# Halving a transformer's last down projection by tokens, with its weights kept resident, and running one norm two steps per matmul group

### What is the reference?

```python
for i in range(DEPTH):          # DEPTH = 2, D_MODEL = 1024, D_FF = 2816
    ...
    # mixer 0: Fourier mixing; mixer 1: neighbourhood attention
    xp = xp + gt_mp * _rmsnorm(mp, g[1])
    xs = xs + gt_ms * _rmsnorm(ms, g[1])
    fp = _rmsnorm(xp, g[2]) * (1.0 + sc_fp) + sh_fp
    fs = _rmsnorm(xs, g[2]) * (1.0 + sc_fs) + sh_fs
    xp = xp + gt_fp * _rmsnorm(_swiglu(fp, ffn_w_gate[i], ffn_w_up[i], ffn_w_down[i]), g[3])
    xs = xs + gt_fs * _rmsnorm(_swiglu(fs, ffn_w_gate[i], ffn_w_up[i], ffn_w_down[i]), g[3])

def _swiglu(h, w_gate, w_up, w_down):
    return (jax.nn.silu(h @ w_gate) * (h @ w_up)) @ w_down

def _rmsnorm(x, g):
    y = x * lax.rsqrt(jnp.mean(x * x, axis=-1, keepdims=True) + EPS)
    return y * g
```

### What does the change do?

Three things are changed. The norm s.1 runs two of its 22 steps in each of p.1's 16 down groups, instead of one. The down stage of s.1 is run twice through all eight dc, first for tokens 0 to 255, then for 256 to 511, in matmuls of 256 columns; for that its eight weight tiles stay resident: the ring wdx grows from 4 to 6 tiles, the two new ones on memory that the p.1 down output held, so that their loads (dc 6 and 7) wait for the last use of block 0 of that. The final norm is split with it: the tail of the first half is interleaved with the second half's matmuls, the outputs of the first half leave in 4 transfers and those of the second in 8.

```diff
-        wdx = ring("wdx", [sb("wdx%d" % i, O_ACT + 22528 + 5632 * i, (NFC, 128)) for i in range(4)])
+        wdx = ring("wdx", [sb("wdx%d" % i, O_ACT + 22528 + 5632 * i if i < 4 else O_A + 5632 * (i - 4), (NFC, 128))
+                           for i in range(6)])
...
         def down_ring(stg_, dc):
-            return (wdx, "wdx") if stg_ == "s.1" and 2 <= dc < 6 else (wd, "wd")
+            return (wdx, "wdx") if stg_ == "s.1" and dc >= 2 else (wd, "wd")
...
+            def last_down():          # TensorE
+                prior = None
+                for half in range(2):
+                    for dc in range(8):
+                        nd = ("dw", "s.1", dc)
+                        r, pre = down_ring("s.1", dc)
+                        wt = r.tile(nd) if half else r.take(nd)
+                        n = ("m", "s.1", dc, half)
+                        b = open_in(psum, n)
+                        pe.wait_ge(*landed(r, pre, nd))
+                        for fc in range(NFC):
+                            if dc + half == 0 and (fc == 0 or fc > 17):
+                                pe.wait_ge(*PROD.of(("s.1", max(fc, 17), 0)))
+                            m = pe.matmul(b[:, 0:256], lhsT=wt[:, fc], rhs=act_t["s.1"][:, fc, half_cols(half)],
+                                          start=fc == 0, stop=fc == NFC - 1)
+                        m.then_inc(*MM.up(n))
+                        if prior:
+                            post_stat("s.1", *prior)
+                        prior = (dc, half)
+                post_stat("s.1", 7, 1)
...
             bg6 = norm("s.1")         # the same on TensorE, ScalarE and VectorE
-            ffn_down("p.1", lambda: next(bg6, None))
+            ffn_down("p.1", lambda: twice(bg6))
             for _ in bg6:
                 pass
             bg7 = norm("p.e")
             ffn_up("s.1", lambda: next(bg7, None))
             for _ in bg7:
                 pass
-            ffn_down("s.1", lambda: None)
-            for _ in norm("s.e"):
-                pass
+            last_down()
...
+            for dc in range(8):       # ScalarE
+                evac_m("s.1", dc, 0)
+            evac_m("s.1", 0, 1)
+            rstd_of(("s.1", "post", 0))
+            for dc in range(1, 8):
+                evac_m("s.1", dc, 1)
+            rstd_of(("s.1", "post", 1))
...
+            def last_down():          # VectorE
+                for dc in range(8):
+                    add_square("s.1", dc, 0)
+                dve.wait_ge(*DVEC.of((1, 1, "g", 1)))
+                for dc in range(8):
+                    add_square("s.1", dc, 1)
+                    last_tail(0, dc)
+                for c in range(8):
+                    last_tail(1, c)
...
             for dc in range(4, 8):    # GpSimd's queue
+                if dc == 6:
+                    pool.wait_ge(*XUP.of(("p.1", 0, 7)))
                 load_down("s.1", dc)
...
+            for i in range(4):        # SyncE's queue
+                sp.wait_ge(*XUP.of(("s.1", 0, 2 * i + 1)))
+                sp.dma_start(out=ys[:, 2 * i:2 * i + 2, 0:256], in_=Xso[:, 2 * i:2 * i + 2, 0:256]).then_inc(
+                    *OUT.up(("s", 0, i), 16))
             for c in range(8):
-                sp.wait_ge(*XUP.of(("s.1", 0, c)))
-                sp.dma_start(out=yT_out["s"][:, c * 512:(c + 1) * 512], in_=Xso[:, c]).then_inc(*OUT.up(("s", c), 16))
+                sp.wait_ge(*XUP.of(("s.1", 1, c)))
+                sp.dma_start(out=ys[:, c, 256:512], in_=Xso[:, c, 256:512]).then_inc(*OUT.up(("s", 1, c), 16))
```

More of the change, by code:

```diff
@@ L126, in emit @@
         for name in list(SIGS) + ["w8_%d" % i for i in range(4)] + ["wd_%d" % i for i in range(2)] + ["wx_%d" % i for i in range(4)] + \
-                ["wdx_%d" % i for i in range(4)] + ["wm_%d" % i for i in range(12)] + \
+                ["wdx_%d" % i for i in range(6)] + ["wm_%d" % i for i in range(12)] + \
                 ["stage_%d" % i for i in range(16)] + ["l_xp%d" % i for i in range(8)] + ["l_d%d" % i for i in range(4)] + ["bm_%d" % i for i in range(4)] + \
@@ L285, in pre_ring, with post_width, half_cols @@
             return ot if blk else st
+        def post_width(stg_, blk):
+            return 256 if stg_ == "s.1" else width(stg_[0], blk)
+        def half_cols(half):
+            return slice(256 * half, 256 * half + 256)
         def post_ring(blk):
@@ L438, in post_stat @@
                 x = (stg_, "post", blk)
-                w = width(stg_[0], blk)
+                w = post_width(stg_, blk)
                 first = summed(stg_) or 0
@@ L990, in rstd_of @@
                 n = ("st",) + x
-                w = width(x[0][0], x[2])
+                w = post_width(x[0], x[2]) if x[1] == "post" else width(x[0][0], x[2])
                 t = rst.take(x)[:, 0:w]
@@ L1067, in evac_m @@
                 x = (stg_, "post", blk, oc)
-                w = width(stg_[0], blk)
+                w = post_width(stg_, blk)
+                m = msb_t["s", 0][:, oc, half_cols(blk)] if stg_ == "s.1" else msb_t[stg_[0], blk][:, oc]
                 if oc == 0 and summed(stg_):
@@ L1078, in evac_m @@
                 act.activation(out=t, in_=psum.tile(n)[:, 0:w], func=AF.Square).then_inc(*SQ.up(x))
-                act.activation(out=msb_t[stg_[0], blk][:, oc], in_=psum.tile(n)[:, 0:w], func=AF.Copy).then_inc(
+                act.activation(out=m, in_=psum.tile(n)[:, 0:w], func=AF.Copy).then_inc(
                     *MSB.up((stg_, oc, blk)))
@@ L1574, in first_tables, with last_tail @@
                                       scalar1=dvv(0, 0, 0)[:, c:c + 1], scalar2=None, op0=ALU.mult).then_inc(*CAP.up(c))
+            def last_tail(half, c):
+                x = ("s.1", "post", half)
+                n = x + (c,)
+                if c == 0:
+                    dve.wait_ge(*RSTD.of(x))
+                    dve.wait_ge(*MSB.of(("s.1", 7, half)))
+                t = tn.take(n)[:, 0:256]
+                ev = tn.before(n)
+                if ev:
+                    dve.wait_ge(*ev)
+                dve.tensor_tensor(out=t, in0=msb_t["s", 0][:, c, half_cols(half)], in1=rst.tile(x)[:, 0:256],
+                                  op=ALU.mult).then_inc(*TN.up(n))
+                if c == 7:
+                    rst.ended(x, TN, n)
+                dve.wait_ge(*TN.of(n))
+                dve.scalar_tensor_tensor(out=Xso[:, c, half_cols(half)], in0=t, scalar=gate_vec("s.1")[:, c:c + 1],
+                                         in1=Xso[:, c, half_cols(half)], op0=ALU.mult, op1=ALU.add).then_inc(
+                    *XUP.up(("s.1", half, c)))
+                tn.ended(n, XUP, ("s.1", half, c))
+            def last_down():
[7 more added lines that the diff above has]
+                    last_tail(1, c)
             def shift_tables():
@@ L2151, in sp_program @@
                                  in_=Xp[:, blk, 2 * i:2 * i + 2]).then_inc(*OUT.up(("p", blk, i), 16))
+            ys = yT_out["s"].rearrange("p (c t) -> p c t", c=8)
+            for i in range(4):
+                sp.wait_ge(*XUP.of(("s.1", 0, 2 * i + 1)))
+                sp.dma_start(out=ys[:, 2 * i:2 * i + 2, 0:256], in_=Xso[:, 2 * i:2 * i + 2, 0:256]).then_inc(
+                    *OUT.up(("s", 0, i), 16))
             for c in range(8):
-                sp.wait_ge(*XUP.of(("s.1", 0, c)))
-                sp.dma_start(out=yT_out["s"][:, c * 512:(c + 1) * 512], in_=Xso[:, c]).then_inc(*OUT.up(("s", c), 16))
-            sp.wait_ge(*OUT.of(("s", 7)))
+                sp.wait_ge(*XUP.of(("s.1", 1, c)))
+                sp.dma_start(out=ys[:, c, 256:512], in_=Xso[:, c, 256:512]).then_inc(*OUT.up(("s", 1, c), 16))
+            sp.wait_ge(*OUT.of(("s", 1, 7)))
             for tc in (3, 4, 5, 6, 7):
```

### What does the profiler show before the change?

The page is one execution under the profiler, slowest core; times in us unless marked ns, Lnnn a source line. Parts: engine busy times, 40 slices in busy tenths (PEclk is TensorE's granted clock), DMA queues, the critical chain, the costliest instruction groups (busy, mean ns, idle before and its releaser), DMA issues.

```text
span 1281.5 us, 21875 instructions; the slowest of 8 cores (1269.1 to 1281.5 us)
## 1 busy us (share of the span) xinstructions
PE 1187.0 (93%) x7239; PEld 602.6 (47%) x7359; DVE 577.2 (45%) x973; ACT 580.2 (45%) x1068; POOL 153.8 (12%) x272
## 2 busy tenths in 40 slices
PE   2898998999999999999989999999999999989994
PEld 1643444455544555555545544644434444434442
DVE  2536354454353564211654333936566533328114
ACT  2466653523544554112587646855545224343121
POOL 5000043110001011101000000011110000101100
PEclk9898999999999999999999999999999999989998
DMA  9997559786467478835645544558554343938991
GB/s 209 172 171 170 116 89 198 154 157 160 81 119 131 92 131 136 158 56 106 134 102 128 123 85 72 94 102 146 96 100 76 59 88 72 172 65 140 170 232 66
DMA packets 49114, 157.96 MB, mean 123 GB/s; under 512 B 5968, under 2 KB 12272, under 8 KB 48752
## 3 DMA queue, kind: packets, MB, share of 16 engines
q0 software_dynamic: 35760, 127.97, 58.0%
q1 hardware_dynamic: 13248, 28.58, 6.5%
HBM read 265.62 MB, written 14.68 MB: 219 GB/s over the span
## 4 chain that ended last, share of the span: by engine, by line
PE 80%; DMA 6%; issue 5%; ACT 5%; DVE 4%; POOL 0%; DVEq 0%; ACTq 0%; POOLq 0%; SPq 0%
PE ps L490 35%; PE ps L529 18%; PE ps L554 5%; PE ps L715 5%; PE ps L576 2%; PE ps L732 2%; DMA wm<-adaW 2%; PE ps L668 2%; DVE tn L1454 2%; DMA wd<-dW 1%; DMA w<-guW 1%; PE ps L431 1%; PE ps L647 1%; ACT pT_s L1336 1%; PE ps L689 1%
## 5 line engine op out<-in xcount | busy, mean ns | idle before, releaser
L490 PE MATMUL ps<-hT_p,w 128*128 128x512 bf16 x1305 | 304.1, 383 | 13.1 <-DMA w<-guW 3.9
L490 PEld LDWEIGHTS ps<-hT_p,w 128*128 128x128 bf16 x1344 | 126.7, 98 | 170.3 <-issue 31.3
L490 PE MATMUL ps<-hT_s,w 128*128 128x512 bf16 (+1 forms) x862 | 164.5, 344 | 5.5 <-ACT hT_s L1017 2.6
L529 PE MATMUL ps<-act_p,wd 128*128 128x512 bf16 x688 | 153.9, 379 | 0.9
L1103 ACT ACTIVATE sg<-ps 128x512 f32<-128x512 f32 (+1 forms) x110 | 61.0, 558 | 195.5 <-PE ps L490 186.9
L1078 ACT ACTIVATE sq<-ps 128x512 bf16<-128x512 f32 x100 | 57.1, 571 | 180.2 <-PE ps L529 140.9
L490 PEld LDWEIGHTS ps<-hT_s,w 128*128 128x128 bf16 x880 | 85.7, 98 | 77.5 <-issue 9.6
L1553 DVE TENSOR_TENSOR acc<-acc,sq 128x512 f32<-128x512 f32 (+1 forms) x59 | 39.4, 668 | 174.1 <-ACT sq L1078 174.1
L529 PEld LDWEIGHTS ps<-act_p,wd 128*128 128x128 bf16 x704 | 68.4, 98 | 81.2 <-issue 1.2
L1336 ACT ACTIVATE pT_s<-ps 128x512 bf16<-128x512 f32 x112 | 63.3, 597 | 55.2 <-DVE ps L1827 34.2
L1526 DVE TENSOR_TENSOR act_s<-sg,ps 128x512 bf16<-128x512 f32 (+1 forms) x66 | 40.1, 608 | 104.5 <-PE ps L490 94.8
(11 more groups left out here) (182 smaller groups left out, 1649.6 us busy)
## 6 DMA issues: line engine op xcount, KB each, us to landing
w<-guW POOLq DMA_DIRECT2D x75, 512.0 KB, 7.4
wd<-dW POOLq DMA_DIRECT2D x28, 704.0 KB, 8.3
w<-adaW POOLq DMA_DIRECT2D x28, 512.0 KB, 6.9
wm<-adaW POOLq DMA_DIRECT2D x20, 512.0 KB, 37.5
stage<-xtok_s SPq DMA_DIRECT2D x16, 512.0 KB, 8.9
w<-qkW POOLq DMA_DIRECT2D x16, 512.0 KB, 5.5
bm<-BM POOLq DMA_DIRECT2D x16, 384.0 KB, 7.3
wx<-guW POOLq DMA_DIRECT2D x11, 512.0 KB, 13.0
```

Of the source, the lines that this page charges most:

```text
L490: m = pe.matmul(b[:, 0:w], lhsT=wt[:, half, dc], rhs=hT_t[g, blk][:, dc], start=dc == 0, stop=dc == 7)
L529: m = pe.matmul(b[:, 0:w], lhsT=wt[:, fc], rhs=act_t[stg_][:, fc, cols(g, blk)], start=fc == 0, stop=fc == NFC - 1)
```

### How fast was the old version?

| | |
|---|---|
| time, median of 3 runs | 1283.93 us |
| time of the profiled execution | 1283.08 us |
| its span, slowest core (all cores: 1269.1 to 1281.5) | 1281.5 us |
| TensorE busy | 1187.0 us (93%) |
| VectorE busy / ScalarE busy | 577.2 us / 580.2 us |
| share of the chain that ended last: TensorE / DMA / issue / ScalarE / VectorE | 80% / 6% / 5% / 5% / 4% |
| bytes moved by DMA on the core | 157.96 MB, mean 123 GB/s |

### What was expected?

TensorE was taken to bound the kernel except at the p.1 to s.1 gate/up border and the end; 6.3 + 4.3 + 0.9 - 1.2 - 0.5 = 9.8 us gained, so 1274.1 us, range 1271.0 to 1278.0.

### Did it help?

The kernel now needs 0.83% less time.

The changed kernel takes 1275.66 us (median of 6 runs) beside 1284.19 us of the kernel before in the same sessions. The ratio is 0.9917, with a 95% interval of 0.9898 to 0.9937: faster by 10.7 us, between 8.1 and 13.1. The median of the six contains two executions with one die at a lower clock; the ratio leaves them out. The profiled execution took 1275.13 us, its span is 1273.5 us.

The account below looks back on a forecast made before the run.

Parts of the forecast that it names:

- Border, 6.3 us gained: From p.1 down to s.1 gate/up: TensorE waits for leftover norm steps; two steps per group recover all 6.3 us.
- Tail shorter by 4.3 us, and the chain of square, sum and root ahead of it by 0.9: At the end: only the second half's eight pairs remain, 7.4 instead of 11.7 us; the 3.0 us before them shrink by 0.9.
- 352 narrow matmuls, 1.2 us lost: Last down stage: 352 matmuls of 256 columns at 113 ns take 39.8 us, where 176 of 512 took 38.6.
- Late down weights, 0.5 us lost: s.1 down, first half: all eight weight tiles must land within some 19 us; dc 7 lands about when needed, 0.5 us allowed.
- The danger named: s.1 down, first half: context output delays dc 7 by 13 us, TensorE stands still, about 1287 us; chance of slower 0.03.
- Two steps cost p.1 nothing, since ScalarE and VectorE are idle: p.1 down: two steps finish the norm in 11 of 16 groups of 4.8 us, using idle ScalarE and VectorE; no cost counted.

### Why was the prediction right, but for three terms?

The prediction was 1274.1 us, 9.8 less than before; the measurement is 1275.66, with a ratio that stands for 10.7 us less. The main cause is as forecast, in two parts. With two norm steps per group of p.1 (the context tokens' last down stage), TensorE enters the last gate/up without waiting: that stage fell from 82.89 to 76.19 us, and with this one line changed in the kernel before the time was 1278.81 us, 0.9940 of before. With the last down stage in two token halves, half of the final norm's tail runs under matmuls: the tail fell from 14.71 to 9.69 us, and with the halves alone the time was 1281.80 us, 0.9968 of before. With both halves' tails held back to the end, the tail took 17.22 us and the time was 1283.05, which shows that the overlap, and not the narrower operations of the tail, shortens the end.

By its steps:

- *Border, 6.3 us gained: right.* It measured 6.7. The loss was found by counting matmuls (15 in 8.05 us) and not by adding up idle times; where the border stood in the kernel with halves alone, the listed idle times were 3.4 us of a loss of 7.3, since matmuls that trickle in one by one, or run at half the clock, count as busy.
- *Tail shorter by 4.3 us, and the chain of square, sum and root ahead of it by 0.9: right.* Together 5.0 us measured against 5.2. Eight pairs take 7.5 instead of 11.7 us, and the chain on half the columns 2.2 instead of 3.0. A pair of 256 columns takes 0.92 us, as estimated from the times at 288. The last transfer, half as large, also ends 0.3 us sooner (2.63 to 2.34), which wasn't counted.
- *352 narrow matmuls, 1.2 us lost: too large.* The stage takes 0.66 us more. The prediction took 113 ns from a stretch with gaps between its groups, and 38.6 us for the whole matmuls, whose stage takes 38.15. In the stage itself 132 matmuls take 14.57 us, 109.2 ns each after the last one's 0.27, beside 215.9 ns for 512 columns: 352 x 109.2 less 176 x 215.9 is 0.44 us, and two sums of 0.11 us that now lie inside the stage are the rest. The Trainium skill (TensorE: Matmul & The Clock Gate, section "Wait — 56ns, not 53.3ns?") gives a warm matmul 2.5 ns on top of its columns at 2.4 GHz; the trace agrees to 0.1 ns at both widths.
- *Late down weights, 0.5 us lost: right in kind, on some cores only.* The eighth weight tile of the last down stage lands within about a microsecond of its turn. Two of eight cores waited (1.13 and 0.43 us), the slowest one not at all, so the medians hold nothing of it. The danger named, that the context output slows the weights until the tile is 13 us late, came about at most in a mild form: beside the output the weights moved at 121 to 144 GB/s on seven cores, after 161 to 173 ahead of it, and at 154 after 156 on the slowest. What slowed them, and how much of the two waits it made, isn't shown; two other cores, slowed to 121 and 122 GB/s, didn't wait. The Trainium skill (DMA: Bandwidth & Descriptors, section "Queues, rings and completion order") says that each engine takes turns between its queues packet by packet; the packet counts agree with it, 244 of weights against 242 of the output in 8 us on the slowest core and 301 against 298 in 12 us on core 2. What the prediction didn't name are the waits for the last gate/up tiles, 0.93 us on the slowest core.
- *Two steps cost p.1 nothing, since ScalarE and VectorE are idle: this step failed.* p.1's down stage grew by 1.1 us, by waits for its own weights, whose mean over the cores rose from 0.67 to 1.72 us. The prediction looked at the engines that do the norm and not at TensorE's own weights. The five profiles with one number of steps throughout agree that two steps cost something here: 80.14, 79.82 and 80.07 us with two steps throughout, 79.06 and 79.28 with one. Why the waits grew stays open. A possible reason: p.1's weights go through two tiles in turn, and eight sums of 0.22 us, which TensorE does for the norm, used to lie in the middle groups and gave the later tiles time to land; moved ahead, they no longer do. With the sums moved back towards the middle the mean wait was 1.38 us, but it was 1.39 with two steps alone and the sums left ahead, so the runs don't tell.

That the forecast came within 1 us of the 10.7 is in part luck: half a microsecond too dear for the narrow matmuls, half a microsecond for late weights that the medians don't show, and 1.1 us too cheap for p.1 nearly cancel.

### What carries over to other kernels?

Work that is spread over the groups of a stage has to end within them: count its steps against the groups, as what is left over is paid at the next stage's first matmuls, one chunk at a time, and again in a lowered clock (here 6.7 us for some six steps left over). A last stage whose end is a reduction over all of its output can be cut along an axis that the reduction doesn't cross, so that half of the tail runs under matmuls; it needs all weights to stay resident, and they must arrive in half the time. Read the waits on every core before a stage is called free of them: here the slowest core and the medians each hid one. Cutting without the overlap makes the end longer (a tail of 17.22 us against 14.71).

### What did the runs show of the hardware?

Halving the columns of a matmul costs nearly nothing in rate: 109.2 ns at 256 columns against 215.9 at 512, 1.2% more for the same work, with new weights loaded for every matmul.

A feed that delivered eight matmuls over 7.5 us, the longest idle time being 1.78 us, was followed by eight at 0.43 us, half of the full rate, though nothing held them: the granted clock over these eight was 0.50 (the kernel with halves alone). Over the 10 us from the border on it was 0.66 in the kernel before, and 1.00 in the changed kernel, where the feed was whole.

A second queue that joined a saturated one came mostly on top, yet the first moved less on seven of eight cores. In the changed kernel the weights' queue alone filled the engines' time (102 to 105%) at 156 to 173 GB/s, by core; beside the context output it moved 154 GB/s on one core and 121 to 144 on the other seven, while the output moved at 89 to 110 GB/s and the packets of the two queues came in nearly equal numbers. Whether the output of the same core, the traffic of the others or the other mix of tiles (4.2 KB a packet ahead of the output on core 2, 5.1 KB beside it) slowed the weights isn't shown.
